# Mixture-of-experts blocks cut into quarters: 44 and 29 blocks of 128 slots instead of 52 and 38, filled by rank of load, and a ring of 14 weight pieces

## The chip, the cores and the metric

One core of one Trainium2 chip runs the whole program in one launch. The time is that of the device, in microseconds (us). The engines are TensorE (PE in the profile, with its weight loads as PEld), VectorE (DVE), ScalarE (ACT), GpSimd (POOL) and SyncE (SP), which issues most of the DMAs.

## The reference, cut to what matters

Two layers. Each mixes tokens (attention and a recurrent branch, not touched here) and then runs a mixture of experts on 512 tokens in layer 0 (context and latent) and on the 256 latent tokens in layer 1. Model width is 1024, an expert's hidden width 256, there are 64 experts and each token goes to 8. All numbers are fp32.

```python
def moe_ffn(h, w_router, b_router, w_eg, w_eu, w_ed, w_sg, w_su, w_sd):
    idx, wts = route(h, w_router, b_router)          # 8 experts and weights for each token
    routed = lax.map(lambda a: grouped_experts(...), (h, idx, wts))
    return routed + swiglu(h, w_sg, w_su, w_sd)

def swiglu(h, wg, wu, wd):
    return (jax.nn.silu(h @ wg) * (h @ wu)) @ wd
```

`grouped_experts` adds, for every token, the eight experts' `swiglu` of it times their weights. So there are 4096 pairs of token and expert in layer 0 and 2048 in layer 1. How many an expert gets depends on the data: counted from the reference for the given inputs, 24 to 145 in layer 0 and 4 to 80 in layer 1.

## The kernel before, in words

The experts are computed in **blocks of 128 slots**, one PE pass over 128 tokens each. Which expert fills which slots is fixed at build time by rank of load: `Plan` (line 91) makes the list `blocks`, and each block is a list of parts `(rank, first partition, slots, first token of the expert in it)`. Ranks 0 to 3 are the experts 0 to 3 themselves (`FIXED`), so that their weights can be fetched before the router has run; the other ranks are the other experts, sorted by load. In layer 0 three ranks have two blocks each, 27 one block, and the rest share a block in pairs of 64 slots: 52 blocks. In layer 1 12 ranks have a block and 52 share in pairs: 38 blocks. Pairs and whole blocks alternate.

**The routing stage** (`shared_route_stage`, line 1533) computes the router and the shared expert, ranks the experts by load, and finds the token of each slot. VectorE makes a one-hot table for four blocks at a time (line 1697), 64 slots wide for each half, and PE turns it into token numbers (`slot_tokens`, line 1777). It needs each token's position in each half, from a product on PE (line 1765) that VectorE stores (line 1687). Meanwhile SP fetches the first 11 weight pieces (6, then 3, then 2 behind the router's scores), and two gate rows (line 1321) into the buffer `r.rows`.

**The expert stage** (`experts_stage`, line 1883). An expert's weights are 3 MB in three pieces of 1 MB: two with the gate and up matrices (each half of the 1024 input rows) and one with the down matrix. They go round a ring of 12 places (`r.room`, line 1514). SP issues piece after piece in the order of the plan (line 1927), each to the place of the piece 12 earlier, and waits until PE has finished the last block that used that one. POOL gathers the tokens of a block (line 1935) and stores the results (line 1946) by indirect DMA, where empty slots move nothing. PE works through a fixed order: gate and up of block n+1, transposes of block n's activation (line 1982), transposes of the tokens of block n+2 (line 1959), down of block n. Line 1972 is the gate and up product, line 1995 the down product:

```python
for k in range(4):
    for rank, at, many, first in blocks[n]:
        last = T.matmul(PS[at:at + many, 2 + p, :], b.xT[:, p, 4 * c + k, at:at + many],
                        weights(rank, c, k), start=c == k == 0, stop=c == 1 and k == 3)
```

Each step k thus runs through the parts of a block, each with its own weights and `many` columns of the array at position `at`. A product in fp32 stands in the profile as two records. ScalarE makes the silu (line 2029), VectorE the product (2062) and the copy of its transpose (2069); both store the result halves (2036, 2076). `act` and `silu` are two buffers.

An expert with more tokens than slots goes through a loop of single items behind the stage (`overflow_combine_stage`), which is empty when nobody has too many. Then y_rows is gathered back to the tokens. y_rows is filled with zeros earlier, beside the branches' merge of layer 0.

Of the kernel before, what the change touches and what calls it, by code (L numbers as in the profile page):

```python
# [18 lines left out]
P = 128  # L19
# [12 lines left out]
NSLOT = 4  # L32
PIECE = SLOT // 3
RING = 2
# [50 lines left out]
M_IOTA, M_TOK, M_PIDX, M_PIDX1, M_OVER = 0, 128, 132, 133, 134  # L85
M_KROW, M_KCOL, M_RANK, M_OFF = 646, 710, 711, 711 + 2 * MAXBLK
M_BASE, M_CAP, M_ROW = M_OFF + 2 * MAXBLK, M_OFF + 2 * MAXBLK + 1, M_OFF + 2 * MAXBLK + 2
# [3 lines left out]
class Plan:  # L91
# [3 lines left out]

    def __init__(self, l):
        double, single = CLASSES[l]
        at = FIXED + double + single
        ones = [[[(r, 0, P, 0)], [(r, 0, P, P)]] for r in range(FIXED, FIXED + double)]
        ones += [[[(r, 0, P, 0)]] for r in range(FIXED + double, at)]  # L100
        pairs = [[[(r, 0, 64, 0), (r + 1, 64, 64, 0)]] for r in range(at, NE, 2)]
        self.blocks = [[(r, 0, P, 0)] for r in range(FIXED)]
        i = j = 0
        while i < len(ones) or j < len(pairs):
            if j * len(ones) < i * len(pairs) or i == len(ones):
                self.blocks += pairs[j]
                j += 1
            else:
                self.blocks += ones[i]
                i += 1  # L110
        self.where, self.cap = [0] * NE, [0] * NE
        self.ends = {}
        for b, parts in enumerate(self.blocks):
            for r, at, slots, first in parts:
                if first == 0:
                    self.where[r] = b * P + at
                self.cap[r] += slots
                self.ends[r] = b
# [5 lines left out]
        self.at = {x: i for i, x in enumerate(self.pieces)}  # L124

# [3 lines left out]
    def halves(self):  # L129

        out = []
        for parts in self.blocks:
            for r, at, slots, first in parts:
                out += [(r, first + x) for x in range(0, slots, 64)]
        return out
# [15 lines left out]
def build(nc, a):  # L151
    ctx = ExitStack()
    with ctx:
# [47 lines left out]
        pieces = [kept_sem(f"expert_weights{i}") for i in range(3 * NSLOT)]  # L201
# [1285 lines left out]
def moe(nc, a, e, l, tiles):  # L1487
# [3 lines left out]
    with ExitStack() as st:  # L1491
# [14 lines left out]
        r.order = e.sb(st, f"expert_order{l}", [1, 2 * nb], I32)  # L1506
# [6 lines left out]
        order = [(first + 1) % RING, 2, first % RING, 3]  # L1513
        r.room = [slots[q][:, x * PIECE:(x + 1) * PIECE] for q in order for x in range(3)]
# [3 lines left out]
        with ExitStack() as st2:  # L1518
# [5 lines left out]
            b.ac = e.sb(st2, f"act{l}", [P, 2, DE])  # L1524
# [8 lines left out]
def shared_route_stage(nc, a, e, r, l, tiles, S, slots, st, block, plan):  # L1533
# [7 lines left out]
    C2 = 2 * nb  # L1541
# [4 lines left out]
    last_slot = slots[NSLOT - 1]  # L1546
# [15 lines left out]
    logits = last_slot[0:NE, at[0]:at[0] + nt * P]  # L1562
# [4 lines left out]
    s_rows, s_lg, s_S = sem(f"moe_rows_loaded{l}"), sem(f"logits_stored{l}"), sem(f"scores_ready{l}")  # L1567
# [15 lines left out]
    perm = e.sb(st, f"half_of_expert{l}", [P, C2])  # L1583
    permT = e.sb(st, f"expert_of_rank{l}", [P, NE])
    tables = e.sb(st, f"rank_tables{l}", [P, 2, P])
    posT = e.sb(st, f"positionT{l}", [P, nt * P])
    posh = e.sb(st, f"half_position{l}", [P, nt, C2])
    empty = e.sb(st, f"slot_empty{l}", [P, nb])
    one = e.sb(st, f"slot_onehot{l}", [P, 2, nt, 2 * EC, 64], FP16)
    s_m, s_pos, s_posr, s_tp, s_pT, s_less, s_rk, s_perm, s_pmt, s_ph, s_phv, s_ord, s_ordv, s_one, s_tok, s_pl = (  # L1590
# [9 lines left out]
    def pair_bank(i):  # L1600

        return 6 if i < 2 else 3
# [878 lines left out]
```

## Time and profile before

| what | us |
|---|---|
| median of 3 runs (lowest, highest) | 2987.3 (2981.54, 2989.53) |
| the profiled execution's own time | 2988.91 |
| its span, first to last instruction | 2987.0 |
| PE busy in the span | 2406.0 (81%) |
| VectorE, ScalarE, GpSimd busy | 1057.8, 604.4, 247.7 |
| moved by DMA | 660.91 MB, 221 GB/s in the mean |

A span is cut by start times in us from the first instruction; a window A:B lists the busy time of each engine in it. The matmuls' ends are modelled by the profiler, their starts are measured. "128\*64" is the part of the array in use, rows by columns, and "128x512" the output. The clock granted to TensorE is given as a share of 2.4 GHz.

### The profile page before, as it was taken

What the parts mean: (1) busy time and instruction counts of PE and PEld (TensorE: products, weight loads), DVE (VectorE), ACT (ScalarE), POOL (GpSimd) and SP (SyncE); (2) the same over time, 40 slices, a digit from 0 to 9 for tenths busy, and PEclk for the clock granted to TensorE, in tenths of its full rate; (3) what the DMA queues carried; (4) which work ended last, traced back from release to release, by engine and by line L of the source; (5) the groups of instructions that cost most, each with busy time, mean ns of one, the idle gap of its engine ahead of it and who ended that gap; (6) DMA issues with size and microseconds to landing.
All of it is one profiled execution on the core that took longest, in us unless ns stands there. A gap on an engine that the chain in (4) does not pass through costs nothing. (4 is left out here: it accounts for less than half of the span.)

```text
span 2987.0 us, 29574 instructions
## 1 busy us (share of the span) xinstructions
PE 2406.0 (81%) x10534; PEld 1476.2 (49%) x10534; DVE 1057.8 (35%) x2022; ACT 604.4 (20%) x1173; POOL 247.7 (8%) x238
## 2 busy tenths in 40 slices
PE   5998866679997699999999349974698698887881
PEld 3886534458875344444444138853477343333330
DVE  3323544763433432111111373244765331111114
ACT  2222222032322111111111032222143211111110
POOL 0000000000000111111111310000000011111113
PEclk7999876789998899999999769976699799999995
DMA  5213433126723277999999541210044589999984
GB/s 221 85 72 117 166 141 113 57 85 254 281 90 139 112 246 259 419 419 410 401 391 382 193 174 72 87 41 0 1 166 158 211 305 420 419 417 413 409 361 141
DMA packets 108163, 660.91 MB, mean 221 GB/s; under 512 B 22448, under 2 KB 22448, under 8 KB 51056
## 3 DMA queue, kind: packets, MB, share of 16 engines
q1 hardware_dynamic: 75184, 583.45, 49.3%
q0 software_dynamic: 32832, 75.56, 6.8%
q8 instruction: 85, 1.39, 0.2%
q14 instruction: 62, 0.51, 0.0%
HBM read 624.28 MB, written 78.68 MB: 235 GB/s over the span
## 5 line engine op out<-in xcount | busy, mean ns | idle before, releaser
L1972 PE MATMUL banks<-weights,gatheredT 128*64 128x512 f32 (+1 forms) x2096 | 649.2, 601 | 60.3 <-DMA weights<-in_wexp 60.0
L1972 PEld LDWEIGHTS banks<-weights,gatheredT 128*64 128x64 f32 (+1 forms) x2096 | 248.0, 158 | 452.1 <-issue 452.1
L1995 PE MATMUL banks<-weights,actT 128*64 128x512 f32 (+1 forms) x1048 | 329.6, 603 | 26.5 <-DMA weights<-in_wexp 25.2
L2069 DVE COPY actT<-banks 128x256 f32<-128x256 f32 x90 | 38.2, 424 | 642.8 <-PE banks L1982 642.8
L335 PE MATMUL banks<-weights_r,hT_high 128*128 128x512 f32 (+1 forms) x592 | 229.4, 388 | 0.0
L1995 PEld LDWEIGHTS banks<-weights,actT 128*64 128x64 f32 (+1 forms) x1048 | 118.4, 158 | 174.3 <-issue 169.8
L1946 POOL DMA_INDIRECT y_rows<-hT,slot_row x90 | 91.0, 1011 | 953.7 <-DVE hT L2076 919.4
L2029 ACT ACTIVATE silu<-banks 128x256 f32<-128x256 f32 x90 | 34.6, 384 | 650.1 <-PE banks L1972 650.1
L2076 DVE COPY hT<-banks 128x512 f32<-128x512 f32 x90 | 62.2, 692 | 257.1 <-PE banks L1995 256.9
L1880 POOL TENSOR_TENSOR weights<-weights 128x256 f32<-128x256 f32 x6 | 10.4, 1729 | 1644.1 <-ACT weights L1848 1644.1
L333 PE MATMUL banks<-hT_high,weights_high_in 128*128 128x512 f32 (+1 forms) x336 | 127.6, 380 | 14.9 <-DVE weights_r L362 14.9
L362 DVE TENSOR_TENSOR weights_r<-weights,weights_high_in 128x512 fp32r<-128x512 f32 (+1 forms) x128 | 79.5, 657 | 135.7 <-ACT weights_high_in L355 135.7
L335 PEld LDWEIGHTS banks<-weights_r,hT_high 128*128 128x128 f32 x592 | 113.7, 192 | 21.8
L335 PE MATMUL banks<-hT_high,weights_r 128*128 128x512 f32 (+1 forms) x336 | 123.0, 366 | 0.0
L335 PE MATMUL banks<-hT_r,weights_high_in 128*128 128x512 f32 (+1 forms) x336 | 122.9, 366 | 0.0
L333 PE MATMUL banks<-weights_high_merge,hT_high 128*128 128x512 f32 x288 | 113.9, 395 | 4.9 <-DVE weights_r L362 4.9
L335 PE MATMUL banks<-weights_high_merge,hT_r 128*128 128x512 f32 x288 | 116.1, 403 | 0.0
L1959 PE MATMUL banks<-constants,hT 128*128 128x128 f32 x720 | 97.0, 279 | 21.7 <-DMA hT<-h_rows,slot_token 20.0
L2036 ACT ACTIVATE hT<-banks 128x512 f32<-128x512 f32 x90 | 53.8, 597 | 294.9 <-PE banks L1995 294.9
L407 PE MATMUL banks<-weights,silu_cond 128*32 128x512 f32 x384 | 74.6, 851 | 42.4 <-ACT b_probs L995 21.8
L1935 POOL DMA_INDIRECT hT<-h_rows,slot_token x90 | 91.3, 1015 | 77.3 <-POOLq L1515 31.3
L362 DVE TENSOR_TENSOR weights_r<-weights,weights_high_merge 128x512 fp32r<-128x512 f32 x144 | 92.7, 688 | 9.2 <-ACT weights_high_merge L355 9.1
(407 smaller groups left out, 3529.8 us busy)
## 6 DMA issues: line engine op xcount, KB each, us to landing
weights<-in_wexp SPq DMA_DIRECT2D x384, 1024.0 KB, 27.1
weights<-in_wseq SPq DMA_DIRECT2D x44, 2048.0 KB
weights<-in_wseq SPq DMA_DIRECT2D x14, 3072.0 KB
y_rows<-constants SPq DMA_DIRECT2D x4, 6656.0 KB, 27.6
h_rows<-weights SPq DMA_DIRECT2D x6, 512.0 KB, 2.9
weights<-in_wseq SPq DMA_DIRECT2D x2, 1088.0 KB
x_resident<-in_x SPq DMA_DIRECT2D x1, 2048.0 KB, 18.5
cv<-mod_rows SPq DMA_DIRECT2D x4, 512.0 KB, 8.0
```

Of the source, the lines that this page charges most:

```text
L333: T.matmul(out, lh, rh, start=start, stop=False)
L335: return T.matmul(out, *second, start=False, stop=False), T.matmul(out, *third, start=False, stop=stop)
L362: self.e.V.tensor_tensor(self.e.ring_low[n % RING][:, at:at + width], w[:, at:at + width], self.high[:, b, 0:width].bitcast(F32), ALU.subt ...
L407: last = e.T.matmul(e.PS[q:q + 32, bank, :], e.sc[:, 2 * k:2 * k + 32], w[:, k * 512:k * 512 + 512], start=k < 4, stop=k >= 4)
L1935: G.indirect_dma_start(b.xg[:, p], None, a["h_rows"], bass.IndirectOffsetOnAxis(ap=r.tok[:, n:n + 1], axis=0), bounds_check=NTOK - 1, oob_ ...
L1946: G.indirect_dma_start(a["y_rows"], bass.IndirectOffsetOnAxis(ap=r.yidx[:, n:n + 1], axis=0), b.y[:, n % 2], None, bounds_check=nb * P - 1 ...
L1959: last = T.transpose(PS[:, k // 4, (k % 4) * P:(k % 4) * P + P], b.xg[:, p, k * P:k * P + P], e.ident)
L1972: last = T.matmul(PS[at:at + many, 2 + p, :], b.xT[:, p, 4 * c + k, at:at + many], weights(rank, c, k), start=c == k == 0, stop=c == 1 and ...
L1995: last = T.matmul(PS[at:at + many, 4 + j, :], b.acT[:, p, k, at:at + many], weights(rank, 2, 2 * k + j), start=k == 0, stop=k == 1)
L2036: A.activation(b.y[:, p, 0:512], PS[:, 4, :], ACT.Copy).then_inc(s_ye, 1)
L2069: V.tensor_copy(b.acT[:, p].rearrange("p k t -> p (k t)"), PS[:, 6, 0:2 * P]).then_inc(s_at, 1)
L2076: V.tensor_copy(b.y[:, p, 512:D], PS[:, 5, :]).then_inc(s_ye, 1)
```

## The change

The plan works in quarters of 32 slots. A table gives the number of quarters for each class of ranks. The ranks are taken in the order heaviest, lightest, second heaviest, second lightest and so on, and laid one behind the other, across block borders; each stretch is cut into parts of 128, 64 or 32 slots that start at a multiple of their size.

```diff
+ROOM = 3 * NSLOT + 2
...
-FIXED_PIECES = 3 * FIXED - 1
-CLASSES = ((3, 27), (0, 8))
+CLASSES = ((4, ((5, 3), (4, 6), (3, 23), (2, 24), (1, 4))), (3, ((3, 8), (2, 28), (1, 24))))
+Q = 32
-ROWBLKS = 52
-MAXBLK = 56
+ROWBLKS = MAXBLK = 44
...
     def __init__(self, l):
...
+        fixed, classes = CLASSES[l]
+        many = [fixed] * FIXED + [q for q, n in classes for i in range(n)]
+        ranks, lo, hi = list(range(FIXED)), FIXED, NE - 1
+        while lo <= hi:
+            ranks += [lo, hi] if lo < hi else [lo]
+            lo, hi = lo + 1, hi - 1
+        self.cap = [Q * q for q in many]
+        self.where, self.ends = [0] * NE, {}
+        self.blocks = [[] for b in range(sum(many) * Q // P)]
+        self.quarters = []
+        at = 0
+        for r in ranks:
+            self.where[r], end = at, at + self.cap[r]
+            self.quarters += [(r, x) for x in range(0, self.cap[r], Q)]
+            while at < end:
+                slots = next(n for n in (P, P // 2, Q) if at % n == 0 and at + n <= end)
+                self.blocks[at // P].append((r, at % P, slots, at - self.where[r]))
+                self.ends[r] = at // P
+                at += slots
```

The ring gets two more places (14), from memory that other tables give back: the one-hot table and several small ones now lie in `r.rows` or in the last weight slot, and `act` in `silu`'s buffer.

```diff
-        r.room = [slots[q][:, x * PIECE:(x + 1) * PIECE] for q in order for x in range(3)]
+        more = e.sb(st, f"more_weights{l}", [P, (ROOM - 3 * NSLOT) * PIECE])
+        order = [(slots[(first + 1) % RING], 3), (slots[2], 3), (more, ROOM - 3 * NSLOT), (slots[first % RING], 3), (slots[3], 3)]
+        r.room = [tile[:, x * PIECE:(x + 1) * PIECE] for tile, n in order for x in range(n)]
...
-            b.ac = e.sb(st2, f"act{l}", [P, 2, DE])
+            b.ac = b.sl
...
-    one = e.sb(st, f"slot_onehot{l}", [P, 2, nt, 2 * EC, 64], FP16)
+    one = r.rows[:].bitcast(FP16).rearrange("p v d -> p (v d)").rearrange("p (c x) -> p c x", c=2)
+    one = one[:, :, 0:nt * 4 * EC * Q].rearrange("p c (t q s) -> p c t q s", t=nt, q=4 * EC)
```

SP's work in the routing stage, and the gate rows at the end of the expert stage:

```diff
-        load_gate_rows(sp, a, l, 5, r.rows, s_rows)
-
-        pieces(0, 6)
+        pieces(0, ROOM - 6)
         for i, t in enumerate(tiles):
             sp.wait_ge(s_hta, i + 1)
             sp.dma_start(a["h_rows"][t * P:t * P + P, :], ht[:, i % 2]).then_inc(s_hs[i % 2], 16)
         sp.wait_ge(s_dn, nt)
-        pieces(6, 9)
+        pieces(ROOM - 6, plan.prefetched)
         for i in range(2):
             sp.wait_ge(s_hs[i], 16 * (nt // 2))
-        sp.wait_ge(s_S, 1)
-        pieces(9, FIXED_PIECES)
-        sp.wait_ge(s_rows, 32)
...
+            sp.wait_ge(s_oc, 1)
+            load_gate_rows(sp, a, l, 5, r.rows, s_rows)
+            sp.wait_ge(s_rows, 32)
```

The tables of slots and the waits:

```diff
-        for i in range(0, nt, 2):
-            last = V.tensor_tensor(posh[:, i:i + 2], PS[:, pair_bank(i), 256:256 + 2 * C2].rearrange("p (t c) -> p t c", t=2),
-                                   e.bc(con[:, M_OFF:M_OFF + C2].unsqueeze(1), P, 2, C2), ALU.subtract)
-        last.then_inc(s_phv, 1)
+        for i in range(nt):
+            V.tensor_tensor(posh[:, i], quarter_ps(i), con[:, M_OFF:M_OFF + NQ], ALU.subtract)
+        V.tensor_copy(r.order[:], order_ps).then_inc(s_phv, 1)
         dve.wait_ge(s_phv, 1)
-        dve.wait_ge(s_ord, 1)
-        V.tensor_copy(r.order[:], order_ps).then_inc(s_ordv, 1)
         for c, (lo, hi) in enumerate(batches):
-            h = 2 * (hi - lo)
+            h = 4 * (hi - lo)
...
                 if n >= 2:
-                    act.wait_ge(s_ac, n - 1)
+                    act.wait_ge(s_h, n - 1)
                 A.activation(b.sl[:, p], PS[:, 2 + p, 0:DE], ACT.Silu).then_inc(s_sl, 1)
...
                 dve.wait_ge(s_sl, n + 1)
-                if n >= 2:
-                    dve.wait_ge(s_h, n - 1)
```

The loops of lines 1972 and 1995 are the same; they now meet blocks of up to four parts.

## Rows read from the trace of the kernel before

**Rows 1.** The page's 40 slices of the span, in tenths; last line GB/s.
```profile
PE   5998866679997699999999349974698698887881
...
DMA  5213433126723277999999541210044589999984
GB/s 221 85 72 117 166 141 113 57 85 254 281 90 139 112 246 259 419 419 410 401 391 382 193 174 72 87 41 0 1 166 158 211 305 420 419 417 413 409 361 141
```

**Rows 2.** Stretches: time, busy (instructions) by engine, granted clock, DMA share, GB/s.
```profile
core 0: us, PE busy (x) PEld busy (x) DVE busy (x) ACT busy (x) POOL busy (x), PEclk, DMA share, GB/s
1049.94:1670.20 620.26, 607.77 (x2119) 272.39 (x2118) 130.44 (x253) 80.90 (x154) 101.21 (x100) 0.99 0.91 358
1049.00:1200.00 151.00, 151.00 (x493) 70.93 (x492) 47.58 (x97) 19.93 (x38) 25.06 (x26) 0.99 0.73 264
1200.00:1665.00 465.00, 453.27 (x1623) 200.76 (x1621) 81.83 (x154) 60.38 (x115) 75.26 (x75) 0.99 0.97 391
2390.29:2921.80 531.51, 457.27 (x1907) 189.85 (x1906) 93.20 (x187) 58.82 (x112) 73.02 (x72) 0.99 0.96 387
2440.00:2900.00 460.00, 390.90 (x1699) 160.47 (x1699) 74.52 (x148) 51.42 (x98) 63.92 (x63) 0.99 1.01 411
```

**Rows 3.** Waits of PE, layer 0, layer 1: us in total, times, longest.
```profile
PE banks L1972 <- DMA weights<-in_wexp: 11.1, 7, 2.1
...
PE banks L1972 <- DMA weights<-in_wexp: 49.0, 40, 2.1
PE banks L1995 <- DMA weights<-in_wexp: 25.2, 16, 2.4
```

**Rows 4.** Timeline of PE, whole blocks in layer 0: start us, us, instruction, count.
```profile
1069.15 7.03 PE L1972 MATMUL banks<-weights,gatheredT 128*128 128x512 f32 x16
...
1077.11 3.60 PE L1995 MATMUL banks<-weights,actT 128*128 128x512 f32 x8
...
1088.50 1.02 PE L1995 MATMUL banks<-weights,actT 128*128 128x512 f32 x2
```

**Rows 5.** The same timeline around two blocks that hold two experts.
```profile
1251.01 3.60 PE L1995 MATMUL banks<-weights,actT 128*128 128x512 f32 x8
...
1262.49 3.65 PE L1995 MATMUL banks<-weights,actT 128*64 128x512 f32 x16
...
1277.67 7.09 PE L1972 MATMUL banks<-weights,gatheredT 128*64 128x512 f32 x32
...
1285.84 3.60 PE L1995 MATMUL banks<-weights,actT 128*128 128x512 f32 x8
```

**Rows 6.** The modulation product on PE, four tiles of 32 columns: timeline.
```profile
32.79 1.92 PE L407 MATMUL banks<-weights,silu_cond 128*32 128x512 f32 x16 [0.34 <-DMA weights<-in_bmod]
```

**Rows 7.** Line 1972: duration ns min/median/max of weight loads and matmuls.
```profile
L1972 PEld LDWEIGHTS banks<-weights,gatheredT x2096: 132/137/337, 1049.7 to 2910.4; 128*64 128x64 f32 x119, 128*128 128x128 f32 x72
L1972 PE MATMUL banks<-weights,gatheredT x2096: 592/592/1061, 1049.9 to 2910.8; 128*64 128x512 f32 x119, 128*128 128x512 f32 x72
```

**Rows 8.** Timeline of DVE, end of the routing stage: layer 0, layer 1.
```profile
1027.30 6.70 DVE L1697 TENSOR_TENSOR slot_onehot<-moe_constants,half_position 128x2048 f16<-128x2048 f32 x3 [3.15 <-PE banks L1784]
...
2367.72 6.37 DVE L1697 TENSOR_TENSOR slot_onehot<-moe_constants,half_position 128x1024 f16<-128x1024 f32 x6 [2.95 <-PE banks L1784]
```

**Rows 9.** Lines 1765 and 1687, which place the tokens in the slots.
```profile
L1765 PE MATMUL banks<-half_of_expert,positionT x12: 272/272/353, 972.8 to 2353.0; 64*128 64x104 f32 x8, 64*128 64x76 f32 x4
...
L1687 DVE TENSOR_TENSOR half_position<-banks,moe_constants x3: 317/363/374, 973.9 to 2353.3; 128x208 f32<-128x208 f32 x2, 128x152 f32<-128x152 f32 x1
```

**Rows 10.** SP's queue: the row issues and all weight issues, each with its landing.
```profile
L1321 SPq DMA_DIRECT2D moe_rows<-mod_rows x2: 424/428/433, 939.5 to 940.0; - x2
...
DMA to landing us min/median/max: 5.0/5.7/6.4
...
L1927 SPq DMA_DIRECT2D weights<-in_wexp x362: 332/338/3710, 1037.8 to 2891.6; - x181
...
DMA to landing us min/median/max: 4.7/27.3/32.4
```

More of the change, by code:

```diff
@@ L96, in __init__ @@
     def __init__(self, l):
[L97 to L118, printed above, removed]
+        fixed, classes = CLASSES[l]
[17 more added lines that the diff above has]
+                at += slots
         self.pieces = self.new_pieces(0, (0, 1))
@@ L124, in __init__ @@
         self.at = {x: i for i, x in enumerate(self.pieces)}
+        self.prefetched = next(i for i, x in enumerate(self.pieces) if x[0] >= FIXED)
     def new_pieces(self, b, cs):
         return [(r, c) for c in cs for r, at, slots, first in self.blocks[b] if first == 0]
[L129 to L135, printed above, removed]
 ALU = mybir.AluOpType
@@ L200, in build @@
         s_rows_set = kept_sem("y_rows_set")
-        pieces = [kept_sem(f"expert_weights{i}") for i in range(3 * NSLOT)]
+        pieces = [kept_sem(f"expert_weights{i}") for i in range(ROOM)]
         chain = [0, 0]
@@ L1544, in shared_route_stage @@
     con = r.con
-    last_slot = slots[NSLOT - 1]
+    last_slot = slots[3]
     at = [0]
@@ L1763, in reorder @@
             for i in range(nt):
-                at = 256 + (i % 2) * C2
-                last = T.matmul(PS[:, pair_bank(i), at:at + C2], posT[0:NE, i * P:i * P + P], perm[0:NE], start=True, stop=True)
-            last.then_inc(s_ph, 1)
+                if i == 3:
+                    pe.wait_ge(s_pmt, 1)
+                T.matmul(quarter_ps(i), posT[0:NE, i * P:i * P + P], perm[0:NE], start=True, stop=True)
             pe.wait_ge(s_pmt, 1)
-            T.matmul(order_ps, con[0:NE, M_PIDX:M_PIDX + 1], perm[0:NE], start=True, stop=True).then_inc(s_ord, 1)
+            T.matmul(order_ps, con[0:NE, M_PIDX:M_PIDX + 1], perm[0:NE], start=True, stop=True).then_inc(s_ph, 1)
         def places():
@@ L1889, in experts_stage @@
     nb = len(blocks)
-    oh = e.sb(st, f"expert_onehot{l}", [P, TOPK, NE])
-    tmp = e.sb(st, f"route_tmp{l}", [P, TOPK, NE])
+    spare = r.rows[:].rearrange("p v d -> p (v d)")
+    oh, tmp = (spare[:, i * TOPK * NE:(i + 1) * TOPK * NE].rearrange("p (k e) -> p k e", k=TOPK) for i in range(2))
     left = e.sb(st, f"position_left{l}", [P, nt, NE])
-    row = e.sb(st, f"expert_row{l}", [P, nt, NE])
-    p8 = e.sb(st, f"top_row{l}", [P, nt, TOPK])
-    ov = e.sb(st, f"over_tmp{l}", [P, 3, NOVER, NE])
+    row = spare[:, 2 * TOPK * NE + 3 * NOVER * NE:][:, 0:nt * NE].rearrange("p (t e) -> p t e", t=nt)
+    p8 = r.f8
+    ov = spare[:, 2 * TOPK * NE:2 * TOPK * NE + 3 * NOVER * NE].rearrange("p (x b e) -> p x b e", x=3, b=NOVER)
     oc = e.sb(st, f"over_cols{l}", [P, 3])
@@ L1905, in experts_stage @@
         room = len(r.room)
-        base = 16 * l * (len(plan.pieces) // room)
+        base = [16 * l * len(range(x, len(plan.pieces), room)) for x in range(room)]
         def loaded(rank, c):
             i = plan.at[rank, c]
-            return e.pieces[i % room], base + 16 * (i // room + 1)
+            return e.pieces[i % room], base[i % room] + 16 * (i // room + 1)
         def weights(rank, c, k):
@@ L1917, in _ @@
         def _(sp):
-            halves = plan.halves()
-            for i in range(FIXED_PIECES, len(plan.pieces)):
+            for i in range(plan.prefetched, len(plan.pieces)):
                 rank, c = plan.pieces[i]
-                at = halves.index((rank, 0))
+                at = plan.where[rank] // Q
                 x = sp.value_load(r.order[0:1, at:at + 1], min_val=0, max_val=NE - 1)
@@ L2403, in moe_constants @@
         plan = Plan(l)
-        for h, (r, first) in enumerate(plan.halves()):
+        for h, (r, first) in enumerate(plan.quarters):
             c[l, :, M_RANK + h], c[l, :, M_OFF + h] = NE - 1 - r, first
```

51 lines of the change are left out of this document (25 added, 26 removed).

## The prediction

> **What bounds the kernel now.** I read the slices first. Of the span only two stretches belong to the code that changes, the two expert stages (and the routing stage just ahead of each). In slices 16 to 21 and 33 to 38 both PE and DMA stand near full, DMA at 360 to 420 GB/s [rows 1]. So the question for each stage is which of the two ends it, and the windows answer it. Layer 0's stage lasts 620.3 us, from the first product at 1049.94 to the end of the last at 1670.2 [rows 2], and PE is busy for 607.8 of it. DMA is at 0.73 up to 1200 and at 0.97 (391 GB/s) behind that [rows 2]. Layer 1's stage lasts 531.5 us, PE is busy for 457.3 and DMA runs at 1.01 (411 GB/s) [rows 2]. The waits say the same: PE waited for weights 11.1 us in layer 0, but 49.0 + 25.2 = 74.2 us in layer 1 [rows 3]. **Layer 0 is bound by PE, with the weight stream close behind it; layer 1 by the weight stream.**
>
> Next, what a block costs on PE. In blocks of one expert the starts of the down product lie 11.39 us apart (1077.11 to 1088.50), with 16 records of gate and up (7.03 us) and 8 of down in it, and transposes between [rows 4]. A record starts every 0.43 us (7.03 less a last record of 0.59 [rows 7], over 15). A block of two experts has twice as many records, 32, and still takes 7.09 us [rows 5]: the halves of 64 columns run side by side. Four tiles of 32 columns do the same: 16 records in 1.92 us, four at a time [rows 6]. But a change of width is paid for. From 1251.01 to 1285.84 three blocks' worth of work passes, with one down product and one gate-and-up product in halves; that is 34.83 us against 3 x 11.39 = 34.17, so 0.66 us for two entries and two exits, **0.165 us for each change of width** [rows 4, 5]. With these prices the plan of before gives 37 x 11.39 + 15 x 12.05 = 602 us in layer 0, and 12 x 11.39 + 26 x 12.05 = 450 in layer 1, against 607.8 and 457.3 busy [rows 2], so the model holds within 7 us.
>
> **The change, part by part.** I wrote out both plans from the code. Layer 0 goes from 52 blocks to 44, layer 1 from 38 to 29. The number of weight pieces stays 192 a layer, 11 of them fetched ahead in either version. The tokens gathered and stored also stay (4096 and 2048 rows), since empty slots move nothing.
>
> *Blocks by kind.* In layer 0 there are 6 blocks of one part, 18 whose parts are all of one width (two of 64 or four of 32) and 20 that hold one part of 64 and two of 32. In layer 1 there are 11 of one width and 18 mixed. The loops of lines 1972 and 1995 go through all parts at each step, so a mixed block goes 64, 32, 32, 64 and so on: two changes of width in each of 8 + 4 steps, 38 x 12 x 2 = 912 changes over both layers. No row shows a 64-column tile and a 32-column tile next to each other, so this cost must be bounded. From below: if tiles of both widths run side by side, as equal ones do [rows 5, 6], it is zero. The other bound: if each change makes PE finish what runs, a step is two groups one after the other, 2 x 2 x 0.43 us, plus two changes. A change then costs at most a record's whole overhang and an uncovered weight load, (0.592 - 0.43) + 0.137 = 0.30 us [rows 7]. I take the second with 0.165, since that is what every measured pair block pays on entry and exit [rows 5], and that row is the nearest: it is the same product on the same operands.
>
> On this rests the sum. The Trainium skill, "TensorEngine Tiling (Array Packing)", section "Tiling Modes", says that changing the mode drains the engine and changing the tile alone does not. The rows agree as far as they go: 0.165 us at each change, nothing between equal tiles. By that rule the 64 and the 32s of a step follow one another.
>
> A mixed block: a step is 4 x 0.43 + 2 x 0.165 = 2.05 us, twelve of them 24.6, and the transposes and gaps 1.1 (11.39 - 24 x 0.43 = 1.07): **25.7 us instead of 11.4.**
>
> *Layer 0.* 6 x 11.39 + 18 x 12.05 + 20 x 25.7 = 68 + 217 + 514 = 799 us of PE. Before, the stage took 620.3 against 602 modelled, 18 us more, of which 11.1 was waiting for weights [rows 3]. The weights move the same bytes in more time, so that wait goes and 7 us stay: 806. **+186 us.**
>
> *Layer 1.* 11 x 12.05 + 18 x 25.7 = 133 + 463 = 596 us of PE. The same 7 us of start-up stay. Of the 74.2 us of waiting I keep 25: blocks 22 to 28 are all of one width and bring 15 new experts, 45 pieces. At 411 GB/s a piece of 1.05 MB takes 2.55 us, less what gathers take, so 45 take some 120 us against 84 of PE; the 14 pieces ahead cover a third. The bounds are 0 and 74. 596 + 7 + 25 = 628 against 531.5. **+97 us.**
>
> *Routing stage.* The one-hot tables are made for 4 blocks at a time, 2048 elements per partition in either layout. They go from 13 to 11 in layer 0 and from 10 to 8 in layer 1, where the last is a quarter full. The last ones stand on the path to the expert stage, 6.70 us for three and 6.37 for six [rows 8], so 2 x 2.2 and 2.3 x 1.1 go: -7 us. Against it, line 1765 has 176 or 116 columns instead of 104 or 76, and line 1687 becomes four and two operations of 0.3 us instead of two and one [rows 9]; PE waits for them before the second gate and up: +2. **-5 us.**
>
> *Edits with no cost, and their cover.* SP's two loads of the gate rows (0.42 us each to issue, 5.7 to land [rows 10]) move behind all weight issues of the stage. Nothing is queued behind them but the end of the stage, and the last weights are issued four blocks before it. Without that cover 6 us would show in each layer. The early weight loads change from 6 + 3 + 2 to 8 + 3, all issued before the end of the router; they are used 20 us later. The zero fill of y_rows (beside the merge) and the constants (read before VectorE needs them) get smaller and lie under other work as before. POOL issues 17 fewer gathers and 17 fewer stores. ScalarE's silu now waits for the transposes of two blocks back, which stand ahead of the product it waits for anyway; VectorE loses its wait on them. SP still issues 181 pieces a layer, each in 0.34 us [rows 10], and three of them at once rather than one.
>
> *Sum*: 186 + 97 - 5 = +278 us on the profiled execution's 2988.9 us, 3267. The median of the runs is 1.6 us lower, so 3265 us.
>
> **The rivals.** *A: the widths mix.* If a 64-column and two 32-column tiles run side by side, a block costs 12 us whatever it holds, PE needs 44 x 12 = 528 us and 29 x 12 = 348, and the weight stream decides both layers. Its bytes: 181 x 1.05 MB + 4096 x 8 KB = 223 MB in layer 0, at 391 GB/s [rows 2] 571 us. To this come 9 us at the start, since three pieces go at once and the next waits for block 0, and 5 behind the last piece: 585, so -35. In layer 1 207 MB at 411 GB/s make 503, with the same 14 and some ring waits 522, so -9. With -5, 2940 us. For it: equal tiles of 64 and of 32 each overlap fully [rows 5, 6], and the 0.165 us was measured between 128 and 64, which share columns and so could not overlap anyway. Against it: each change of width in these rows is paid. It wins over the time of before as soon as more than two thirds of the mixed steps overlap: 528 + 20 x 13.7 / 3 = 619 us in layer 0 (13.7 is what a mixed block costs over 12). The Trainium skill, "TensorE: Matmul & The Clock Gate", section "Part 3: Packing small matmuls", describes the position as a mask in each instruction, with tiles on different columns overlapping; by that alone the time is 2940 us, and the rows agree for equal widths.
>
> *B: dear changes.* The widths do not mix and a change costs 0.30 us: 912 x 0.135 = 123 us more, of which layer 1's waits give some back: 3370 us.
>
> *C: nothing moves.* The widths mix, but the start of layer 0 stays starved (DMA at 0.73 [rows 2], the first five blocks still bring one expert each) and the stream never recovers it; then only the routing stage and a few us are gained: 2980 us.
>
> *D: the change does not do what it says.* If an expert got more tokens than its slots, the overflow loop would run, with a 3 MB load (8 us at 391 GB/s), a block of 11.4 us and its way back to the tokens all in a row: some 30 us an item, by estimate. Counting the reference's routing for the given inputs, I find no such expert; the closest has 60 tokens in 64 slots and 28 in 32.
>
> **How the numbers follow.** The forecast (3190 to 3330: a change of width at half and at four thirds of 0.165 us moves it by -75 and +50, the bounds on layer 1's waits by up to 25 and less) gets 0.52, B 0.04, A 0.38 (2915 to 2965), C and D 0.06. The predicted time is that of the likeliest. Both signs hold much of the chance, so the range must span them: 2925 to 3320. A measurement of this kernel can tell about 0.3% from no change. Slower by more than that are the forecast, B and D: 0.57. Faster is A, and half of C: 0.40. Within it: 0.03.
>
> **What the profile will show.** If I am right: in the timeline, the records of a mixed block come in groups two at a time, 32 slots of 0.43 us for gate and up, and such a block takes 25 to 26 us; PE is busy for about 800 and 600 us of the two stages, and DMA falls to 280 GB/s in layer 0. If A is right, three records start together, a block takes 12 us, and PE waits for weights for 40 us and more in layer 0 and over 150 in layer 1. I am wrong too if the mixed blocks are slow but the clock granted in the stages leaves 0.99 [rows 2], or if the routing stage gets longer.

## The result, and the profile after

The kernel with the change takes **3227.5 us** in the median of 4 runs (3224.3 to 3231.1), against 2987.5 beside it: ratio 1.0807, 95% interval 1.0788 to 1.0826. The profiled execution spans 3229.2 us. Two stretches were near full on both counts [rows 1]. The one of layer 0 is now full on PE alone, and that of layer 1 is full on both only near its end:

```profile
PE   5998766699977999999999619974697799999971
...
DMA  5214432147232666688888362210044567789995
GB/s 205 87 59 156 157 131 105 40 155 285 107 157 89 231 257 243 245 326 338 344 335 342 132 232 93 79 39 0 25 171 157 213 254 291 266 340 414 414 419 200
```

In layer 0's stage DMA stands at sixes and eights where six nines stood, and the GB/s are about 340 where they were about 400. The windows of the two expert stages, cut as in [rows 2] from the first product to the end of the last:

```profile
core 0: us, PE busy (x) PEld busy (x) DVE busy (x) ACT busy (x) POOL busy (x), PEclk, DMA share, GB/s
1055.30:1832.34 777.04, 775.76 (x3215) 210.02 (x3214) 113.50 (x221) 68.26 (x130) 84.81 (x84) 1.00 0.75 284
2554.60:3167.17 612.57, 579.90 (x2297) 140.73 (x2296) 73.93 (x151) 44.55 (x85) 54.64 (x54) 1.00 0.84 333
```

Layer 0's stage went from 620.3 to 777.0 us (+156.7), with PE busy for 775.8 of it; layer 1's from 531.5 to 612.6 (+81.0). The routing stages, from SP's issue of the router's weights to the first product of the expert stage, went from 111.3 to 114.7 and from 62.1 to 63.9 us (+5.2). All else together moved by -0.7 us. The sum is the +242.2 between the two spans (3229.2 less 2987.0). PE's waits for weights, against [rows 3]:

```profile
PE banks L1964 <- DMA weights<-in_wexp: 15.8, 13, 2.2
...
PE banks L1987 <- DMA weights<-in_wexp: 10.9, 8, 3.1
...
PE banks L1987 <- DMA more_weights<-in_wexp: 3.0, 2, 1.6
PE banks L1964 <- DMA more_weights<-in_wexp: 2.8, 2, 1.5
```

They all lie in layer 1: 32.5 us instead of 74.2, and 24.7 of them behind 3050 us, in its last blocks; layer 0 has none left. And a mixed block on PE, in the timeline, against the pure ones of [rows 4, 5]. In the second half of this piece one of the 32-column parts happens to have its weights in `more_weights`, so that the merged rows break at it and the steps can be seen one by one:

```profile
1105.28 3.60 PE L1987 MATMUL banks<-weights,actT 128*128 128x512 f32 x8
1108.81 15.95 PE L1964 MATMUL banks<-weights,gatheredT 128*32 128x512 f32 x48
1124.69 0.44 PE L1974 MATMUL banks<-constants,silu 128*128 128x128 f32 x2
1124.97 1.04 PE L1951 MATMUL banks<-constants,hT 128*128 128x128 f32 x8
...
1139.29 1.62 PE L1964 MATMUL banks<-weights,gatheredT 128*64 128x512 f32 x3
1140.30 0.62 PE L1964 MATMUL banks<-more_weights,gatheredT 128*32 128x512 f32 x1
1140.75 0.59 PE L1964 MATMUL banks<-weights,gatheredT 128*32 128x512 f32 x1
1140.76 0.59 PE L1964 MATMUL banks<-more_weights,gatheredT 128*32 128x512 f32 x1
1141.28 1.62 PE L1964 MATMUL banks<-weights,gatheredT 128*64 128x512 f32 x3
...
1146.49 0.62 PE L1987 MATMUL banks<-weights,actT 128*32 128x512 f32 x1
...
1154.43 7.13 PE L1964 MATMUL banks<-weights,gatheredT 128*128 128x512 f32 x16
```

The gate and up of the first mixed block (48 records) takes from 1108.81 to 1124.69, 15.9 us, where a whole block takes 7.03 [rows 4]. In the second, the 64-column part starts at 1139.29, the first records of the two 32-column parts at 1140.30, their second ones at 1140.75, and the next 64 at 1141.28 (the row of "x3" is two records of 64 and one of the 32s). A step lasts 1.985 us. It is two groups one behind the other, never three tiles at once. In no trace of this case does a record of 64 columns start less than 0.52 us from one of 32. Down goes the same way, 1146.49 to 1154.43: 7.9 us for 3.6. A mixed block is 15.9 + 1.15 + 7.9 = 25.0 us. Where down ends and the next product begins on tiles of one narrow width these overlap (8 times in layer 0, 9 times in layer 1).

At the head of the stage, the routing: PE's timeline in layer 0 and, in the second fence, the first gather on POOL.

```profile
977.99 8.83 PE L1710 MATMUL banks<-weights,hT 128*128 128x512 f32 x16 [1.41 <-DVE expert_order L1681]
...
1049.78 1.97 PE L1951 MATMUL banks<-constants,hT 128*128 128x128 f32 x8 [11.18 <-DMA hT<-h_rows,slot_token]
1053.54 1.97 PE L1951 MATMUL banks<-constants,hT 128*128 128x128 f32 x8 [1.79 <-DMA hT<-h_rows,slot_token]
1055.30 1.06 PE L1964 MATMUL banks<-weights,gatheredT 128*128 128x512 f32 x1
```

```profile
1040.54 1.16 POOL L1927 DMA_INDIRECT hT<-h_rows,slot_token  x1 [14.05 <-POOLq L1508]
```

The second gate and up of the shared expert in layer 0 of the kernel before, and its first down product in layer 1, before (L1737) and after (L1727):

```profile
974.65 7.13 PE L1720 MATMUL banks<-weights,hT 128*128 128x512 f32 x16 [0.48 <-DVE half_position L1687]
...
2345.90 5.17 PE L1737 MATMUL banks<-weights,weights 128*128 128x512 f32 x8
...
2508.65 6.71 PE L1727 MATMUL banks<-weights,weights 128*128 128x512 f32 x8
```

### The profile page after: what moved, and what is told of

Its sections match the earlier page's. It is cut to its first block and busy times, and to the rows that moved or that the text cites. A ratio compares the mean times of both kernels' runs of the same rounds, so it can differ in the third digit from the quotient of the medians.

```text
span 3229.2 us, 32102 instructions
## 1 busy us (share of the span) xinstructions
PE 2703.8 (84%) x11970; PEld 1366.5 (42%) x11970; DVE 1015.6 (31%) x1953; ACT 577.4 (18%) x1122; POOL 213.7 (7%) x204
## 5 line engine op out<-in xcount | busy, mean ns | idle before, releaser
L1964 PE MATMUL banks<-weights,gatheredT 128*32 128x512 f32 (+2 forms) x2752 | 793.6, 603 | 17.2 <-DMA weights<-in_wexp 15.8
L1964 PEld LDWEIGHTS banks<-weights,gatheredT 128*32 128x32 f32 (+2 forms) x2752 | 170.1, 121 | 581.6 <-issue 581.6
L1987 PE MATMUL banks<-weights,actT 128*32 128x512 f32 (+2 forms) x1368 | 390.7, 609 | 13.6 <-DMA weights<-in_wexp 10.9
L2059 DVE COPY actT<-banks 128x256 f32<-128x256 f32 x73 | 30.9, 424 | 806.0 <-PE banks L1974 806.0
L1987 PEld LDWEIGHTS banks<-weights,actT 128*32 128x32 f32 (+2 forms) x1368 | 81.7, 121 | 260.0 <-issue 257.1
L1964 PE MATMUL banks<-more_weights,gatheredT 128*32 128x512 f32 (+2 forms) x448 | 177.9, 603 | 1.5 <-DMA more_weights<-in_wexp 1.5
L2066 DVE COPY hT<-banks 128x512 f32<-128x512 f32 x73 | 50.5, 692 | 361.9 <-PE banks L1987 361.7
L1938 POOL DMA_INDIRECT y_rows<-hT,slot_row x73 | 73.6, 1009 | 1231.5 <-DVE hT L2066 1211.8
L2028 ACT ACTIVATE hT<-banks 128x512 f32<-128x512 f32 x73 | 43.6, 597 | 402.9 <-PE banks L1987 402.9
L1951 PE MATMUL banks<-constants,hT 128*128 128x128 f32 x584 | 79.4, 281 | 24.8 <-DMA hT<-h_rows,slot_token 24.8
```

The costliest lines, as they stand in the source:

```text
L1938: G.indirect_dma_start(a["y_rows"], bass.IndirectOffsetOnAxis(ap=r.yidx[:, n:n + 1], axis=0), b.y[:, n % 2], None, bounds_check=nb * P - 1 ...
L1951: last = T.transpose(PS[:, k // 4, (k % 4) * P:(k % 4) * P + P], b.xg[:, p, k * P:k * P + P], e.ident)
L1987: last = T.matmul(PS[at:at + many, 4 + j, :], b.acT[:, p, k, at:at + many], weights(rank, 2, 2 * k + j), start=k == 0, stop=k == 1)
L2028: A.activation(b.y[:, p, 0:512], PS[:, 4, :], ACT.Copy).then_inc(s_ye, 1)
L2059: V.tensor_copy(b.acT[:, p].rearrange("p k t -> p (k t)"), PS[:, 6, 0:2 * P]).then_inc(s_at, 1)
L2066: V.tensor_copy(b.y[:, p, 512:D], PS[:, 5, :]).then_inc(s_ye, 1)
```

## The experiments

The theory (T) is that of the forecast: tiles of 64 and of 32 columns take turns, each turn is as long as a whole product, and a change of width costs 0.13 us more (read from the step above, with 0.4285 us from one record to the next of equal width: (1.985 - 4 x 0.4285) / 2 = 0.135). Its rivals: the taking of turns is not the loss, but the changes are, so that few changes cost little (R1); the order in which the parts stand does not matter, and the loss lies in their number, in their weights or in the rest of the change (R2).

**1. Blocks of one narrow width: quads.** Any block that holds a part of 32 has its parts of 64 cut into two of 32. The slots, the experts in each block, the pieces and the ring stay as in the kernel after.

```diff
+        for b, parts in enumerate(self.blocks):
+            if Q in [slots for r, at, slots, first in parts]:
+                self.blocks[b] = [(r, at + x, Q, first + x) for r, at, slots, first in parts for x in range(0, slots, Q)]
```

> The kernel after, but in every block that holds a part of 32 slots the part of 64 is computed as two parts of 32, so no block mixes widths; slots, blocks, weights and their order stay. Theory T (tiles of 64 and of 32 columns take turns, each change costs 0.135 us): the 38 mixed blocks fall from 24.1 us to about 12.1, PE stops being the bound, the weight stream sets both stages, and the time is 2945 us (2930 to 2965), 1.4% below the kernel before. Rival R1 (the widths would overlap, but each change of width in itself costs 0.5 us): the same time. Rival R2 (it is the number of parts and experts in a block that costs, by records, weight loads or reads): four parts instead of three, so 3230 us or more.

Measured: 2926.9 us, ratio 0.9795 (0.9766 to 0.9823). More instructions for the same slots, and 300 us less. Three rows of PE's timeline in such a block, the windows of the two stages, and the waits for weights:

```profile
1201.65 0.60 PE L1967 MATMUL banks<-weights,gatheredT 128*32 128x512 f32 x3
1201.67 0.59 PE L1967 MATMUL banks<-more_weights,gatheredT 128*32 128x512 f32 x1
1202.08 3.62 PE L1967 MATMUL banks<-weights,gatheredT 128*32 128x512 f32 x32
```

```profile
1050.78:1622.70 571.92, 526.46 (x3695) 199.24 (x3694) 113.45 (x221) 68.27 (x130) 84.80 (x84) 0.99 0.95 386
2344.50:2861.70 517.20, 379.11 (x2729) 133.22 (x2728) 73.88 (x151) 44.58 (x85) 54.63 (x54) 0.93 0.97 395
```

```profile
PE banks L1967 <- DMA weights<-in_wexp: 111.4, 56, 5.4
...
PE banks L1990 <- DMA weights<-in_wexp: 49.3, 21, 4.9
...
PE banks L1967 <- DMA more_weights<-in_wexp: 18.3, 8, 5.5
...
PE banks L1990 <- DMA more_weights<-in_wexp: 3.0, 2, 1.7
```

Four tiles (three with weights in one place, one in the other) start within 0.02 us, next ones 0.43 later. The stages take 571.9 and 517.2 us, and PE now waits for weights for 182 us in all (44 in layer 0 and 138 in layer 1). The whole loss of the change was the mixing of widths; the rest of the change gains 2%.

**2. Tiles grouped by width: by_width.** The kernel after, with one more loop around the steps of each half of gate and up, and around down, so that a mixed block changes its width 6 times and not 24.

```diff
-                    for k in range(4):
-                        for rank, at, many, first in blocks[n]:
...
+                    for width in (P, P // 2, Q):
+                        for k in range(4):
+                            for rank, at, many, first in blocks[n]:
+                                if many == width:
```

> The kernel after, but a mixed block computes all steps of its 64-slot part first and then those of its 32-slot parts (inside each half of gate and up, and inside down): the same products, 6 changes of width a block instead of 24. T: 18 x 0.135 = 2.4 us off each of 38 mixed blocks, 92 us in all, of which layer 1 gives some 15 to 20 back in waits for weights: 3150 us (3135 to 3175). R1: the 12.1 us that a mixed block costs more are 24 changes of 0.5, of which 18 go, so 9.1 us a block, 346 us, cut by the weight stream: about 2960 us. R2: no change, 3227 us.

Measured: 3160.4 us, ratio 1.0577 (1.0551 to 1.0603). That is the value of T; R1's is 200 us away. What stays is the two groups, one after the other. The timeline from the down product of a mixed block to the gate and up of the next block, which holds four parts of 32 and no 64:

```profile
1244.35 1.04 PE L1951 MATMUL banks<-constants,hT 128*128 128x128 f32 x8
1245.32 5.92 PE L1991 MATMUL banks<-weights,actT 128*64 128x512 f32 x18
1250.65 0.62 PE L1966 MATMUL banks<-weights,gatheredT 128*32 128x512 f32 x2
1251.07 0.60 PE L1991 MATMUL banks<-weights,actT 128*32 128x512 f32 x2
1251.11 0.60 PE L1966 MATMUL banks<-weights,gatheredT 128*32 128x512 f32 x2
...
1251.96 7.43 PE L1966 MATMUL banks<-weights,gatheredT 128*32 128x512 f32 x58
1259.32 0.44 PE L1976 MATMUL banks<-constants,silu 128*128 128x128 f32 x2
```

From 1245.32 down goes first with its 64s and then with its 32s, and at 1250.65 the next block's gate and up, all of 32s, already runs beside down's last 32s: different products, different weights, equal width. Only equal widths overlap.

**3. There and back: there_and_back.** The kernel after, with the parts in reverse at every second step, so that one step ends with the width with which the next begins.

```diff
-                        for rank, at, many, first in blocks[n]:
+                        for rank, at, many, first in blocks[n][::1 - k % 2 * 2]:
...
-                        for rank, at, many, first in blocks[n]:
+                        for rank, at, many, first in blocks[n][::1 - k * 2]:
```

> The kernel after, with the parts of a block taken there and back: 64, 32, 32 at one step and 32, 32, 64 at the next, in gate and up and in down. Every step still has its 64 and its 32s one after the other, but a mixed block has 12 changes of width instead of 24, 456 fewer over both layers. If all that the taking of turns costs beyond the two groups is the change itself, at 0.135 us as read from a step of the profile after, 61 us go: 3166 us. At the 0.098 us that by_width gave (67 us for 684 changes) 45 us go: 3183. If a change costs nothing and by_width won for another reason (its tiles of one width standing together over a whole half), the time stays at 3227.

Measured: 3193.9 us, ratio 1.0668 (1.0643 to 1.0693); 41 us less by the ratios, 34 by the medians. The expectation of 456 changes fewer was wrong: counting the records of the two traces in order of their start, the changes of width in the stages fell by 203 in layer 0 (544 to 341) and 178 in layer 1. That is 10 a mixed block, not 12: the change at the end of each of the two products stays. Layer 0's stage, all PE, fell by 22.1 us: **0.109 us a change**. by_width took 361 changes and 43.8 us from the same stage, 0.121 each. A mixed block's gate and up:

```profile
1235.38 15.00 PE L1964 MATMUL banks<-weights,gatheredT 128*32 128x512 f32 x48
1250.31 0.44 PE L1974 MATMUL banks<-constants,silu 128*128 128x128 f32 x2
1250.58 1.04 PE L1951 MATMUL banks<-constants,hT 128*128 128x128 f32 x8
1251.55 7.62 PE L1987 MATMUL banks<-weights,actT 128*64 128x512 f32 x24
```

1235.38 to 1250.31 is 14.93 us instead of 15.88. With the one at its end the product has 9 changes instead of 16, so 0.95 us for 7 changes, 0.136 each, the same as in the step above. The gate and up of a mixed block in by_width has 4 and takes 14.27 us: 1.61 us for 12, 0.134 each. So inside a product a change costs 0.135 us. The stage gives back some 5 us less than that in either kernel, and this must lie outside the mixed products; in which rows stays open.

**4. Pairs of before made mixed, and made narrow.** In the kernel before, the second part of each pair runs as two tiles of 32 columns (pairs_64_32_32), or both parts do (pairs_of_32s). Nothing but PE's tiles changes: same plan, tables, ring and weights.

```diff
+        def cut(parts):
+            out = []
+            for rank, at, many, first in parts:
+                if at == 64:
+                    out += [(rank, at, 32, first), (rank, at + 32, 32, first + 32)]
+                else:
+                    out.append((rank, at, many, first))
+            return out
...
-                        for rank, at, many, first in blocks[n]:
+                        for rank, at, many, first in cut(blocks[n]):
```

> The kernel before with its 52 and 38 blocks; only the second half of each pair block is computed as two parts of 32 with the same weights. Nothing else of the change is in it. T: 41 pair blocks cost 12.1 us more, 15 x 12.1 = 181 us in layer 0, 26 x 12.1 = 315 in layer 1 less most of the 74 us of waiting for weights: 3415 us (3390 to 3450). R1: the same. R2: one more part in a block, without a new expert, slots or weights: 2987 to 3020 us.

> The kernel before, with each pair block computed as four parts of 32 (two for each expert). T and R1: all four run side by side, the time of before, 2987 us within 6. R2: twice the records of the pair blocks, the slowest of all, over 3100 us.

Measured: 3435.0 us, ratio 1.1491 (1.1464 to 1.1519), and 2989.2, ratio 0.9993 (0.9978 to 1.0009). The mixing alone makes the kernel before 15% slower (layer 0's stage 801.2 us, so 12.1 us more for each of its 15 pair blocks), and twice the number of tiles, all equal, costs nothing. R2 falls with this: neither parts nor instructions nor the new plan are needed for the loss.

**5. What the rest of the change gives, in the version without mixing.** Three edits of quads: a ring of 12 instead of 14 places (quads_12, `[...][:12]` on `r.room`); ranks in order of load instead of heavy and light in turn (quads_by_rank, `ranks = list(range(NE))`); and the four lightest ranks right behind the fixed ones (quads_light_start):

```diff
-        ranks, lo, hi = list(range(FIXED)), FIXED, NE - 1
+        light = 4
+        ranks = list(range(FIXED)) + list(range(NE - 1, NE - 1 - light, -1))
+        lo, hi = FIXED, NE - 1 - light
```

> The kernel quads with a ring of 12 weight pieces instead of 14 (the two last places are left unused). With the widths out of the way the weight stream bounds both stages (PE waited for it 42 us in layer 0 and 138 in layer 1 of quads). If two more places matter at all, two less let the stream stand still more often while the one-expert blocks run: by moving the blocks' times and the pieces' rate on paper, 6 us more in layer 0 and 5 in layer 1, 2938 us (2930 to 2946). If the ring never ran dry: 2927 within 4.

> The kernel quads with the ranks laid one behind the other from heavy to light, not heavy and light in turn; blocks, slots and pieces stay the same in number. If the order only matters through the weight stream: in layer 0 the first half of the blocks brings one expert or less each and leaves the stream idle, the last bring three and four and wait for it; on paper 23 us more in layer 0 and 3 in layer 1: 2953 us (2940 to 2970). If the order is of no use: 2927 within 4.

> The kernel quads, but the four lightest ranks come straight behind the four fixed experts, and heavy and light alternate from there. The stream of quads is at 0.87 in the first 130 us of layer 0 and at 1.01 behind it. If the rest of its loss lies at the start, 11 us less in layer 0, nothing in layer 1: 2916 us (2908 to 2924), the fastest kernel here. If not: 2927 within 4.

Measured: 2937.1 (ratio 0.9826, 0.9800 to 0.9852), 2944.1 (0.9839, 0.9813 to 0.9865) and 2915.0 us (0.9755, 0.9729 to 0.9780). The three intervals overlap with that of quads (0.9766 to 0.9823), so the medians alone show little: 12 us less for the third, 17 more without the turns of heavy and light, 10 more without the two places. The stages in the traces, the only stretches in which these edits change PE's work, say more. With the four light ranks at the start layer 0's stage is 563.4 us instead of 571.9, and 8.3 us of the 13.9 between the two spans lie between the stages, in code that the edit leaves as it is. Without the turns layer 0's stage is 590.3 us, 18 more, and layer 1's 515.2, 2 less. Without the two places they are 578.5 and 528.3 us instead of 571.9 and 517.2, so 7 and 11 more. In a kernel bound by its weight stream each of them shows; in the kernel after, whose PE never waits for weights in layer 0, they can bring nothing there.

**6. The start of the stage: gathers_first.** quads_light_start, with SP waiting for the second block's tokens ahead of its first weight issue in the stage (`sp.wait_ge(s_xg[1], 16)`).

> quads_light_start in which SP issues no weight piece of the expert stage before the second block's tokens have landed. Theory G (the three weight pieces issued at once slow the first two gathers, which start the stage): the time from the first gather's issue to PE's first transposes falls from 9.2 us, as in the profile after, towards the 7.7 of before, and the two sets of transposes stand 2.8 us apart instead of 3.8; but the weight stream of layer 0 starts some 9 us later, and layer 0 now is near its bound by the stream (DMA at 1.00 behind the start). 2917 us, 2910 to 2925. Rival (the longer start has another cause): the start stays at 9.2 us, and the later stream alone shows, 2922 to 2930.

Measured: 2903.6 us, ratio 0.9715 (0.9697 to 0.9734), the lowest median of all; its interval overlaps with that of quads_light_start. The first rows of PE, and the first gather on POOL:

```profile
1045.62 1.97 PE L1957 MATMUL banks<-constants,hT 128*128 128x128 f32 x8 [6.91 <-DMA hT<-h_rows,slot_token]
1048.47 1.94 PE L1957 MATMUL banks<-constants,hT 128*128 128x128 f32 x8 [0.87 <-DVE gatheredT L2053]
1050.20 6.33 PE L1970 MATMUL banks<-weights,gatheredT 128*128 128x512 f32 x10
```

```profile
1040.66 1.17 POOL L1933 DMA_INDIRECT hT<-h_rows,slot_token  x1 [14.04 <-POOLq L1513]
```

From gather to PE it takes 1045.62 - 1040.66 = 4.96 us; in quads_light_start it is 8.78. The second set of transposes stands 2.85 us behind the first, not 3.76. So the weight issues do hold up the gathers, and this was half of the expectation. How many pieces are issued does not show at the first gather: with three it takes 9.24 us in the kernel after and 8.86 in quads, with one 7.73 in the kernel before (1037.64 to 1045.37) and 8.77 in quads_12. It shows at the second: with one piece, in the kernel before and in quads_12, the two sets stand 2.84 us apart, with three, in the kernel after and in quads, 3.76 and 3.75. The other half was wrong: SP's first piece goes out 6.9 us later (1047.83 instead of 1040.97), and this costs layer 0's stage 0.8 us (564.2 for 563.4), not 9. The two profiled spans differ by 3.6 us, less than the 11 of the medians: 4.9 us at layer 0's start and 2.9 from gather to first product in layer 1 are won, 0.8 goes in layer 0's stage, and the rest is lost between the stages, where PE is busy for 3.1 us more (493.2 for 490.1). The runs of gathers_first lie in two groups, three near 2902 and two near 2910 us, and the profiled one is of the second.

**7. The wait ahead of the shared expert: order_last, both_edits.** In the kernel after VectorE copies the experts' order ahead of the signal for which PE waits. order_last puts the copy behind it; both_edits is this and gathers_first together.

```diff
-            V.tensor_tensor(posh[:, i], quarter_ps(i), con[:, M_OFF:M_OFF + NQ], ALU.subtract)
-        V.tensor_copy(r.order[:], order_ps).then_inc(s_phv, 1)
+            last = V.tensor_tensor(posh[:, i], quarter_ps(i), con[:, M_OFF:M_OFF + NQ], ALU.subtract)
+        last.then_inc(s_phv, 1)
...
+        V.tensor_copy(r.order[:], order_ps)
```

> quads_light_start with VectorE's copy of the experts' order behind the signal that PE waits for, instead of ahead of it. Theory: PE's wait ahead of the shared expert's second gate and up is the VectorE rows in front of it, so it falls from 1.41 us by about 0.3, and if the lower clock behind it hangs on this wait the gate and up that follows gets shorter too, 8.8 us towards 7.1; 2911 to 2915 us. Rival: the wait is that of the four positions, and the clock goes down as before: the stage is 0.3 us shorter and no more.

> quads_light_start with the edits of gathers_first and of order_last together. They act at different places of the routing stage and at its end, so their gains should add: -11 us and -4.5 us by the medians, 2899 us (2894 to 2905). Rival: the lower clock behind the wait comes back for another reason, or the weight stream decides both stages and the 2.7 us of the earlier start are lost at its first wait: 2904.

Measured: 2910.5 us (ratio 0.9735, 0.9716 to 0.9753) and 2909.0 (0.9719, 0.9701 to 0.9736). PE's timeline in order_last, at the place of the first row of the fence of the kernel after:

```profile
978.41 7.13 PE L1716 MATMUL banks<-weights,hT 128*128 128x512 f32 x16 [1.18 <-DVE weights L1685]
```

The wait falls from 1.41 to 1.18 us, and the gate and up behind it from 8.83 to 7.13; the granted clock in these 16 us is 0.97, against 0.86 in the kernel after. So it is in every trace of the new plan: 1.41 and 8.83 us in the eight with the copy ahead, 1.18 and 7.13 in order_last and both_edits. In layer 0 the expert stage begins 2.3 us earlier. But in layer 1 of the same trace the shared expert's down takes 6.66 and 5.28 us where quads_light_start has 5.02 and 3.70, and nothing in the edit touches it. The same happens to both_edits: its layer 0 begins and ends 4 us earlier than in gathers_first, and then these 4 us are lost between the two expert stages. Windows of that stretch in both_edits, and in gathers_first:

```profile
1610.40:2330.50 720.10, 498.95 (x2376) 397.42 (x2377) 349.77 (x653) 197.81 (x382) 42.87 (x38) 0.80 0.28 107
```

```profile
1614.40:2328.80 714.40, 493.16 (x2378) 392.73 (x2374) 349.89 (x653) 197.89 (x382) 43.03 (x38) 0.81 0.29 108
```

PE is busy for 5.8 us more for the same work at 0.80 instead of 0.81. The gains did not add, and not because of the weight stream (the stages last 564.6 and 517.0 us, as in gathers_first). The timed runs of both kernels fall into the same two groups (2901 to 2904 and 2909 to 2912 us), so their medians can't be told apart, and which of the two is faster stays open, as does what decides between the groups.

## Why the prediction was right, and where its sizes were off

**The mechanism** (widths take turns, two changes a step) held: quads and pairs_64_32_32 show that the mixing is the loss, and by_width that it is the turns and not the changes. No row of before had a 64 beside a 32, though: the forecast gave this 0.52 and the overlap 0.38, a choice and not a reading. The Trainium skill, "TensorEngine Tiling (Array Packing)", section "Tiling Modes", says that a change of mode drains the engine and a change of the tile alone does not; the traces agree: a change costs 0.135 us inside a product, and equal tiles start one behind the other within 0.04 us in nearly all groups. The rule that gave rival A, from the Trainium skill, "TensorE: Matmul & The Clock Gate", section "Part 3: Packing small matmuls", is that tiles at different positions of the array overlap. The traces bear it out here only among tiles of one width: a 64 and a 32 never start within 0.52 us.

**Layer 0: +186 forecast, +156.7 measured.** The term that missed is the mixed block, 25.7 us. With the stage's own 777.0 us it is (777.0 - 7 - 68 - 217) / 20 = 24.3. The forecast took 0.165 us for a change, from entries and exits of a pair block. In a step of mixed tiles it is 0.135, which takes 0.7 us off a block. The other 0.7 us lie outside the mixed products; neighbouring blocks sometimes meet on one width, and down and the next product then even overlap, but how much of the 0.7 this is was not measured. The count was not at fault: 24 changes for each mixed block and 4 for each other narrow one make 552 in layer 0 and 476 in layer 1, and 544 and 466 stand in the trace. This makes the 29 us. The whole sum was 36 too high (278 for 242), with 16 too much in layer 1 and 10 too little in the routing stages, so one miss hid a part of the others.

**Layer 1: +97 forecast, +81.0 measured.** The same term, with 18 mixed blocks: (612.6 - 7 - 32.5 - 133) / 18 = 24.4 us, so 23 us less than forecast; and the waits for weights kept 32.5 us instead of the 25 taken, mostly in the last blocks, where the forecast had put them.

**The routing stages: -5 forecast, +5.2 measured.** This step failed in its sign, and a longer routing stage was one of the forecast's own signs of being wrong. Two of its terms held. The one-hot tables at the end got fewer: in layer 0 the stretch from the last shared gate and up to the first gather fell from 27.2 to 24.5 us, in layer 1 that from the last shared down to the first gather from 9.9 to 6.9, so -5.8 us for the -7 forecast. PE's wait ahead of the second gate and up rose from 0.48 to 1.41 us in layer 0 and from 0.19 to 0.73 in layer 1, +1.5 for the +2 forecast.

What the forecast left out was the clock and the gathers. Behind the longer wait in layer 0 the clock granted was 0.86 instead of 0.97, which made that product 8.83 us instead of 7.13; order_last shows that both go together. In layer 1 the two down products of the shared expert took 6.71 and 5.21 us instead of 5.17 and 3.70, 3.1 us more for the same records; the clock from the router's weights to the first gather was 0.88 and then 0.87, against 0.93 and 0.90 before, and no run isolates what lowered it. And from the first gather to the first product it takes 14.8 instead of 12.3 us in layer 0 and 13.9 instead of 13.0 in layer 1. Of this the second gather is 0.9 us in each layer, from three pieces at once instead of one, as quads and quads_12 show. Why the first is 1.5 us slower in layer 0 (in layer 1 it is 0.2 faster) stays open. The forecast had counted what the pieces cost SP to issue, and not what they do to a gather that lands beside them.

**The edits costed at nothing** (gate rows behind the weights, the zero fill, the constants, silu's wait, fewer gathers) do not show as a cost: the stretches outside the two expert and two routing stages add up to -0.7 us. This is +2.0 ahead of them, +0.5 between them and -3.2 behind them. The last stands in all ten kernels with the new plan (60.7 to 63.4 us behind layer 1's stage, against 65.1 to 65.2 in the three with the old one), and the forecast had no term for it; which edit brings it was not tried.

**The rivals.** A fell in the kernel after, but its other half was sound: its 585 and 522 us for stages bound by the stream, and 2940 in all, were given for tiles that mix. quads makes all tiles of a block equal and lands at 571.9, 517.2 and 2926.9. B's 0.30 us a change is nowhere near the 0.135 of the runs. C's starved start shows in quads only in part (DMA at 0.89 up to 1200, against 0.73 before), and behind that it runs at 0.98 (403 GB/s) up to 1620.

## What to carry to other kernels

When tiles of the array are packed side by side, give all that run at the same time one width, even if wide parts have to be cut in two: twice the number of equal tiles cost nothing here (0.9993), one unequal one cost a second pass (1.1491). Cost a plan by passes of the engine, not by filled slots. And when a stage starts on small gathers, try to hold the bulk loads back until these have landed: here layer 0's stage began 4.9 us sooner and layer 1's came 2.9 us sooner behind its first gather, and a stream begun 6.9 us later cost its stage 0.8, though the timed runs do not set the two kernels clearly apart.

## What the runs showed of the hardware beyond the expectation

A record on one tile overlaps with that of another product, of another block, as long as the width is the same (1250.65 in by_width). Loads of a megabyte issued beside the gathers of 128 rows delay these: in layer 0 the first gather reaches PE in 4.96 us with none, 7.73 and 8.77 with one, 8.86 and 9.24 with three, and the second one lands in 4.7 us with none, 7.4 and 8.3 with one, 11.1 and 11.5 with three. And some 3 to 9 us of this kernel go with the granted clock in stretches that no edit touches: PE's busy time between the expert stages was 490.1 us in quads_light_start, 493.2 in gathers_first and 498.9 in both_edits for the same work, at a clock of 0.82, 0.81 and 0.80.
